# Scan: low-rank products on quarters of the PE array, biases added at eviction, spreads as transposes

## The chip, the cores and the metric

One core of one Trainium2 chip runs the whole program. The metric is device time in microseconds; the median of several runs counts. Engines are named as in the profile: PE (TensorE matmul), PEld (its weight loads), DVE (VectorE), ACT (ScalarE), POOL (GpSimd), SP (SyncE, which issues the DMAs).

## The reference, cut to what matters

Two transformer blocks in float32 on 512 tokens of width 1024, with 256 context tokens ahead of the first. The first block has a bidirectional delta-rule scan over 16 heads of 64 channels. What the change touches is how its rates and decays are made, for both directions, from low-rank columns of the input projection, and two norms:

```
def decay(dw, w0, w2):
    w = -jax.nn.softplus(-(w0 + jnp.tanh(dw) @ w2)) - 0.5
    return jnp.exp(-jnp.exp(heads(w)))

d_f = decay(dwf, p["w0"][0], p["w2"][0]);  d_b = decay(dwb, p["w0"][1], p["w2"][1])
a_f = jax.nn.sigmoid(p["a0"][0] + daf @ p["a2"][0])
a_b = jax.nn.sigmoid(p["a0"][1] + dab @ p["a2"][1])
kk = heads(k * p["k_k"])
kk = kk * lax.rsqrt(jnp.maximum(jnp.sum(kk * kk, -1, keepdims=True), 1e-12))
...
y = ((y - mu) * lax.rsqrt(var + GN_EPS)).reshape(B, T, D_A) * p["lnx_g"] + p["lnx_b"]
```

`dw` and `da` have 64 columns for each direction; `w2` and `a2` are 64 by 1024 for each. Behind the scan come a gated merge, a layer of 16 experts, and a second block of attention.

## The kernel before

`stage_low_rank` makes the tanh of the decay columns (`th`), the rate columns (`da`) and the sigmoid of the gate columns for all 768 tokens. `stage_scan` then loops over eight blocks j of 128 channels (two heads); with its lead-in and drain that is a loop of turns -1 to 8. A turn has three groups of four scan steps (steps 0 to 11 of 64 tokens each: four of context, eight of the sequence), each with five levels of a triangular inverse: (s, l) with s from 0 to 2, l from 0 to 4. In group 0 the scan steps are the last four of block j-1, while the inverse is already that of block j.

Every engine has its own written-out program with the same loop, and a function `beside(j, (s, l, 0 or 1))` that names what other work stands at which place. On PE a place is: the product of the level (L806, often with other products between), the right side of the scan step with the scores of a later step between (L908, L775), `beside(.., 0)`, the solve (L948), the correction (L886, L888), the read-out (L973), `beside(.., 1)`. The fifth level has `correct_last` (L868, L871) instead, which also turns the start of the next group's inverse. Between them ACT negates the right side (L1189) and copies the solved step (L1194), and DVE masks the product (L1484), subtracts the correction (L1495, L1497) and updates the state. All of these products have 64 by 64 weights, so four of them, for two heads and two kinds of operand, lie on different quarters of the 128 by 128 array.

The other work is done for the block b = j+1 or a = j-1: the projections of K, R and V (L727, L723) in pieces, the shift of neighbouring tokens on DVE (L401 to L407 for K's sequence tokens), rates and decays, the lengths of k, and the norm and gate of the finished block. Rates and decays are `rates(b, i)` and `decays(b, i)`: i = 0 and 1 are the two directions over 512 tokens, i = 2 both directions over the 256 context tokens, side by side in one bank. The rate's weights lie in a tile padded with zeros, so that all 128 rows of `da` can be streamed:

```
last = mm(o[:], a2pad[:, i, :], da[:, 0:T], start=True, stop=True)     # L688
last = mm(o[:], w2a[:, i, :], th[:, i, 0:T], start=True, stop=True)    # L701
```

`w2a` has the bias w0 as a 65th row against a row of ones in `th`; a0 is a bias of ACT's sigmoid (L1205 to L1210). They stand at (0,3) and (0,4). Lengths and deviations are found as columns, widened on ACT (L1274, L1392) and spread over the rows by a product with the identity (L749, L1019), six and four of 128 columns a turn.

All this goes through three PSUM banks used in rotation (`Scratch`): `take` on PE waits until the reader of the use three before has finished, `fill` tells the reader, `free` tells PE. SP loads parameters (16 rows, turned into columns by PE, L678), weights of the next block's rates and decays when those of the block before have been used, and the projection weights. POOL makes the start of each inverse (L1422, L1424) after ACT's copy `part_moved` (L1253).

Of the kernel before, what the change touches and what calls it, by code (L numbers as in the profile page):

```python
# [11 lines left out]
P = 128  # L12
# [398 lines left out]
def stage_low_rank(k, hT, w, loaded, th, da, sg, masks):  # L411
# [5 lines left out]
    with ExitStack() as s, nc.Block() as block:  # L417
        z = k.sb("z_low", [P, 3, TA], s)

        @block.gpsimd  # L420
        def _(pool):
            pool.memset(th[HEAD:HEAD + 1], 1.0)

# [21 lines left out]
        def _(act):  # L445
            act.wait_ge(shift_done, 1 * PER)
            for d in range(2):
                act.activation(th[0:HEAD, d, :], z[HEAD * d:HEAD * d + HEAD, 0, :], ACT.Tanh)
# [113 lines left out]
def stage_scan(k, hT, th, da, sg, ya, spare, m, first_chunk, first_loaded, loose):  # L562
# [20 lines left out]
    with ExitStack() as s:  # L583
        wj = first_chunk[:].rearrange("p j n -> p (j n)")[:, 0:3 * KT * P].rearrange("p (j i c) -> p j i c", j=KT, i=3)
        prow = k.sb("prow", [16, P], s)
        pcol = k.sb("pcol", [P, 3, 17], s)
        w2a = k.sb("w2a", [HEAD + 1, 2, P], s)
        a2pad = k.sb("a2pad", [P, 2, P], s)
# [46 lines left out]
        w0 = A["w0"].rearrange("l d (n c) -> n l d c", c=P)  # L635
        w2 = A["w2"][0].rearrange("d r (n c) -> n r d c", c=P)
# [34 lines left out]
        def _(pe):  # L671
            mm = pe.matmul

            def turn_params(j):
                if live(j):
                    pe.wait_ge(S["p_loaded"], 144 * (j + 1))
                    o = sc.take(pe, "par", j)
                    sc.fill(pe.transpose(o[:, 0:16], prow[:], k.ident[0:16, 0:16]), "par", j)  # L678

            def rates(j, i):  # L680
                if not live(j):
                    return
                if i == 0:
                    pe.wait_ge(S["a2_loaded"], 32 * (j + 1))
                    pe.wait_ge(S["zeroed"], 1)
                o = sc.take(pe, "rate", j, i)
                if i < 2:
                    last = mm(o[:], a2pad[:, i, :], da[:, 0:T], start=True, stop=True)  # L688
                else:
                    for d in range(2):  # L690
                        last = mm(o[:, TC * d:TC * d + TC], a2pad[:, d, :], da[:, T:TA], start=True, stop=True)
                sc.fill(last, "rate", j, i)

            def decays(j, i):
                if not live(j):
                    return
                if i == 0:
                    pe.wait_ge(S["w2_loaded"], 32 * (j + 1))
                o = sc.take(pe, "decay", j, i)
                if i < 2:  # L700
                    last = mm(o[:], w2a[:, i, :], th[:, i, 0:T], start=True, stop=True)  # L701
# [326 lines left out]
            def beside(j, at):  # L1028
# [11 lines left out]
                if at == (0, 2, 1):  # L1040
                    project(b, K_X, 3)
# [2516 lines left out]
```

## Time and profile before

| | |
|---|---|
| median of 3 runs | 3083.61 us (3080.73 to 3090.38) |
| span of the profiled execution | 3081.5 us (no other time of that execution is recorded; the median lies 2.1 us above it) |
| PE busy | 2780.4 us, 90% |
| DVE, ACT, POOL busy | 1181.2, 614.0, 255.1 us |
| scan stage | from 84.2 to 964.2 us of the span |
| mean granted clock of PE | 0.968 |

The profile is one execution with the start and the duration of each instruction. A float32 product is recorded as two instructions (two passes), a transpose as one. Ends of products are modelled and lie behind the last column by a latency, so begins are the better ruler. A wait that several things could end is put down to the one that came last.

### The profile page before, as it was taken

The numbers are of one execution on the slowest core, as the hardware profiler recorded it, in microseconds if no ns is written. First come the engines' busy times: TensorE is split into PE (matmuls) and PEld (weight loads), VectorE is DVE, ScalarE is ACT, GpSimd is POOL, SyncE is SP. The second block draws the span as 40 slices with busy tenths as digits, with TensorE's granted clock in tenths as the row PEclk, the third lists the DMA queues.
The fourth block names the chain that finished last, engine by engine and source line by source line (L and its number), as shares of the span: only waits on it lengthen the run. The fifth ranks groups of instructions, "written<-read, shape, count | busy, mean of one in ns | idle before, by whom it ended". The sixth has DMA issues, their size and how long they took to land. (4 is left out here: it accounts for less than half of the span.)

```text
span 3081.5 us, 69351 instructions
## 1 busy us (share of the span) xinstructions
PE 2780.4 (90%) x31022; PEld 1511.3 (49%) x31022; DVE 1181.2 (38%) x2615; ACT 614.0 (20%) x1260; POOL 255.1 (8%) x285
## 2 busy tenths in 40 slices
PE   6799999999988999997988989889886999899998
PEld 3476677667764444443433433333333455455553
DVE  3455565566553673154022022021113244423333
ACT  3232333233321010001000000000002344322322
POOL 1211221121110000001000000000000111110000
PEclk9899999999999999998999999999998999999999
DMA  5100000000004873266999999999994410042210
GB/s 175 46 19 12 26 26 20 12 26 26 5 32 142 297 270 113 82 237 250 427 430 430 430 430 431 430 431 430 430 430 191 144 53 25 15 119 62 61 41 28
DMA packets 192412, 561.11 MB, mean 182 GB/s; under 512 B 32140, under 2 KB 119714, under 8 KB 167558
## 3 DMA queue, kind: packets, MB, share of 16 engines
q1 hardware_dynamic: 192134, 556.90, 46.2%
q8 instruction: 236, 3.87, 0.5%
q14 instruction: 42, 0.34, 0.0%
HBM read 554.32 MB, written 2.27 MB: 181 GB/s over the span
## 5 line engine op out<-in xcount | busy, mean ns | idle before, releaser
L2213 PE MATMUL bank<-arena,xe 128*64 128x512 f32 x1024 | 346.9, 605 | 36.1 <-DMA gates<-in_exp_w_dram 22.6
L727 PE MATMUL bank<-arena 128*128 128x512 f32 x384 | 205.0, 655 | 13.8 <-DVE vj L1545 7.9
L2213 PEld LDWEIGHTS bank<-arena,xe 128*64 128x64 f32 x1024 | 107.9, 139 | 186.7 <-issue 174.9
L3234 PE MATMUL bank<-arena 128*128 128x512 f32 x384 | 175.8, 605 | 3.7 <-PEq L78 3.7
L2213 PE MATMUL bank<-arena,hidT 128*64 128x512 f32 x512 | 171.6, 599 | 1.9 <-DMA gates<-in_exp_w_dram 1.7
L2663 PE MATMUL bank<-arena 128*128 128x512 f32 x320 | 147.8, 612 | 8.1 <-ACT arena L2824 8.1
L2213 PE MATMUL bank<-mg_ring,xe 128*64 128x512 f32 x256 | 119.3, 621 | 23.4 <-DMA u<-in_exp_w_dram 23.4
L2213 PE MATMUL bank<-ys,xe 128*64 128x512 f32 x256 | 114.3, 600 | 26.6 <-DMA arena<-in_exp_w_dram 26.6
L2437 DVE TENSOR_TENSOR x<-x,bank 128x512 f32<-128x512 f32 x64 | 43.7, 686 | 239.6 <-PE bank L2251 239.6
L1484 DVE TENSOR_TENSOR pm<-bank,m_level 128x512 f32<-128x512 f32 x120 | 82.8, 690 | 122.4 <-PE bank L806 121.3
L2213 PE MATMUL bank<-u,xe 128*64 128x512 f32 x256 | 119.7, 623 | 0.0
L2213 PE MATMUL bank<-gates,xe 128*64 128x512 f32 x256 | 118.1, 616 | 0.0
L886 PE MATMUL bank<-pm,XT 64*64 64x32 f32 x3072 | 107.0, 220 | 9.6 <-DVE pm L1484 7.8
L888 PE MATMUL bank<-XT,pm 64*64 64x32 f32 x3072 | 110.8, 222 | 2.0 <-issue 1.9
L3234 PEld LDWEIGHTS bank<-arena 128*128 128x128 f32 x384 | 70.7, 192 | 84.4 <-issue 84.4
L806 PEld LDWEIGHTS bank<-X,px 64*64 64x64 f32 x2560 | 86.0, 135 | 47.6 <-DVE XT L1497 24.0
L806 PE MATMUL bank<-X,px 64*64 64x64 f32 x2560 | 98.6, 224 | 10.0 <-DVE XT L1497 6.4
L886 PEld LDWEIGHTS bank<-pm,XT 64*64 64x64 f32 x3072 | 99.5, 136 | 14.5 <-DVE pm L1484 10.6
L2430 DVE TENSOR_TENSOR hid<-hid,bank 128x512 f32<-128x512 f32 x32 | 19.8, 683 | 226.3 <-PE bank L2213 226.3
L2443 DVE TENSOR_TENSOR ex_y<-bank,gt_row 128x512 f32<-128x512 f32 x16 | 10.3, 687 | 246.9 <-PE bank L2213 246.9
L727 PEld LDWEIGHTS bank<-arena 128*128 128x128 f32 x384 | 69.0, 202 | 71.8 <-issue 59.6
L2663 PEld LDWEIGHTS bank<-arena 128*128 128x128 f32 x320 | 60.8, 196 | 83.1 <-issue 74.3
(539 smaller groups left out, 5638.1 us busy)
## 6 DMA issues: line engine op xcount, KB each, us to landing
arena<-in_exp_w_dram SPq DMA_DIRECT2D x96, 2048.0 KB, 27.4
gates<-in_exp_w_dram SPq DMA_DIRECT2D x24, 2048.0 KB, 30.4
ys<-in_exp_w_dram SPq DMA_DIRECT2D x24, 2048.0 KB, 26.7
mg_ring<-in_exp_w_dram SPq DMA_DIRECT2D x24, 2048.0 KB, 26.7
u<-in_exp_w_dram SPq DMA_DIRECT2D x24, 2048.0 KB, 31.2
ws_w<-in_ada_w_dram SPq DMA_DIRECT2D x40, 1024.0 KB, 5.3
arena<-in_odd_w_in_dram SPq DMA_DIRECT2D x32, 512.0 KB, 3.9
arena<-in_w_in_dram SPq DMA_DIRECT2D x24, 512.0 KB, 3.9
```

Source lines behind the costliest of these rows:

```text
L727: last = mm(PROJ[:], wj[:, c, i, :], hT[:, c, 0:T], start=(c == 0), stop=(c == KT - 1))
L806: last = mm(INV[c, cs(q)], part(4 * g + q // 2, q % 2, 0, 0)[h], X[h, (j * GROUPS + g) % 2, q, :], start=True, stop=True)
L886: mm(into(INV, h, q), XT[c, g, q, :], blocks(pm[c, q, :], b, 0), start=True, stop=True)
L888: last = mm(into(INVT, c, q), pm[c, q, :], blocks(XT[c, g, q, :], b, 1), start=True, stop=True)
L1484: tt(pm[:], INV[:].rearrange("p (q t) -> p q t", q=8), m["level"][:, l, :].unsqueeze(1).to_broadcast([P, 8, HEAD]), ALU.mult).then_inc(S[" ...
L2213: r[e] = mm(out[a, :], lhs[j][:, a], w[:, j, 512 * c:512 * c + 512], start=(first and j == 0), stop=(last and j == len(lhs) - 1), skip_gro ...
L2430: dve.tensor_tensor(hid[:, f, :], hid[:, f, :], bank[4 + f][:], ALU.mult).then_inc(S["hid_made"], 1)
L2437: dve.tensor_tensor(x1[:, n, c], x1[:, n, c], bank[scatter_bank(q, o)][:], ALU.add).then_inc(S["added"], 1)
L2443: dve.tensor_tensor(y[:, c], bank[4 + h][:], row[:, c], ALU.mult).then_inc(S["y_moved"], 1)
L2663: last = mm(o[:], w[:, c, i, :], hT[:, i, :], start=(i == 0), stop=(i == KT - 1))
L3234: last = mm(o[:], w[:, i, t, :], hT[:, t, :], start=(t == 0), stop=(t == KT - 1))
```

## The change

Rates: the two directions' weights lie in one tile `a2j` without padding, direction d in the rows of half d. For each direction and half of the channels there is one product of 64 rows and 64 columns. `from_low_rank` issues four of them for a pair of banks: first direction d into channel half d, for both, then into the other halves. Decays go the same way, with `th` as 128 rows by 768 tokens; their bias w0 becomes a parameter column (18 rows in place of 16) and is added by ACT's sigmoid. Context tokens of a rate and of the other direction's decay make one such pair (`context_of`). The blocks are placed at (0,2,0), (0,3,0), (0,4,0) and (0,4,1) on PE, and the sigmoids on ACT at (0,2,1), (0,3,0), (0,3,1), (0,4,0) and (0,4,1). The spreads of lengths and deviations become transposes. Two memsets on POOL go; one tanh stands for two.

```
             def from_low_rank(j, pair):
+                banks = [sc.take(pe, name, j, 2 * context + d) for name, d, context in pair]
+                for c in range(2):
+                    for (name, d, context), o in zip(pair, banks):
+                        w, low = (a2j, da) if name == "rate" else (w2j, th)
+                        half = H[c ^ d]
+                        out, tokens = (o[half, 0:TC], low[H[d], T:TA]) if context else (o[half, :], low[H[d], 0:T])
+                        last = mm(out, w[H[d], half], tokens, start=True, stop=True)
+                        if c:
+                            sc.fill(last, name, j, 2 * context + d)
+            def both_directions(j, name):
+                if live(j):
+                    weights_ready(j, name)
+                    from_low_rank(j, ((name, 0, 0), (name, 1, 0)))
+            def context_of(j, d):
+                if live(j):
+                    from_low_rank(j, (("rate", d, 1), ("decay", 1 - d, 1)))
...
                     for t in range(4 * i, min(4 * i + 4, NT)):
-                        last = mm(o[:, (t - 4 * i) * P:(t - 4 * i + 1) * P], sqj[:, t * P:t * P + P], k.ident[:], start=True, stop=True)
+                        last = pe.transpose(o[:, (t - 4 * i) * P:(t - 4 * i + 1) * P], sqj[:, t * P:t * P + P], k.ident[:])
...
-                    last = mm(o[:, t * P:t * P + P], ysq[:, t * P:t * P + P], k.ident[:], start=True, stop=True)
+                    last = pe.transpose(o[:, t * P:t * P + P], ysq[:, t * P:t * P + P], k.ident[:])
...
                 if at == (0, 2, 1):
                     project(b, K_X, 3)
+                if at == (0, 2, 0):
+                    both_directions(b, "rate")
                 if at == (0, 3, 0):
-                    rates(b, 0)
+                    both_directions(b, "decay")
                 if at == (0, 3, 1):
-                    rates(b, 1)
-                    rates(b, 2)
                     to_tokens(j, "B", 0)
                 if at == (0, 4, 0):
+                    context_of(b, 0)
                     to_tokens(j, "K", 0)
-                    decays(b, 0)
                 if at == (0, 4, 1):
+                    context_of(b, 1)
                     center(a)
-                    decays(b, 1)
-                    decays(b, 2)
                     project(b, K_V, 0)
...
                 load(prow[14:16, :], a0[j], "p_loaded")
+                load(prow[16:18, :], w0[j], "p_loaded")
...
-                load(w2a[0:HEAD], w2[j], "w2_loaded")
-                load(w2a[HEAD:HEAD + 1], w0[j], "w2_loaded")
+                for d in range(2):
+                    load(w2j[H[d], :], w2[j, d], "w2_loaded")
...
             def decay(j, i):
...
+                d = i % 2
+                z = o[:, 0:TC] if i >= 2 else o[:]
+                steps = slice(0, CTX_STEPS) if i >= 2 else slice(CTX_STEPS, STEPS)
+                sc.free(f(sums[:, d, steps, 1:], by_steps(z[:, ::-1] if d else z), ACT.Sigmoid, bias=col(j, 16 + d)), "decay", j, i)
...
+                if at == (0, 2, 1):
+                    rate(b, 0)
+                    rate(b, 1)
                 if at == (0, 3, 0):
-                    rate(b, 0)
+                    decay(b, 0)
                 if at == (0, 3, 1):
                     part_moved(j, 1)
-                    rate(b, 1)
-                    rate(b, 2)
+                    decay(b, 1)
                     tokens(j, "B", 0)
                 if at == (0, 4, 0):
+                    rate(b, 2)
+                    decay(b, 3)
                     tokens(j, "K", 0)
                     copy_y(a)
-                    decay(b, 0)
                 if at == (0, 4, 1):
                     x0(j, 1)
+                    rate(b, 3)
+                    decay(b, 2)
                     centered(a)
-                    decay(b, 1)
-                    decay(b, 2)
```

## Rows read from the trace of the kernel before

**Rows 1.** Windows: length, busy us (x instructions) of PE, PEld, DVE, ACT, POOL; clock; DMA.
```profile
333.50:435.00 101.50, 96.56 (x2739) 69.53 (x2736) 58.58 (x121) 33.64 (x68) 17.85 (x15) 0.98 0.07 19
...
964.20:1412.00 447.80, 422.41 (x1956) 198.34 (x1956) 220.12 (x360) 35.57 (x66) 10.93 (x7) 0.97 0.57 206
```

**Rows 2.** PE in order of time, one turn: start, us from first to last end, what, count.
```profile
373.58 1.13 PE L688 MATMUL bank<-da,a2pad 128*128 128x512 f32 x2
...
376.01 1.12 PE L688 MATMUL bank<-da,a2pad 128*128 128x512 f32 x2
...
377.93 0.97 PE L791 MATMUL bank<-m_id,bt 64*64 64x64 f32 x26
378.69 0.27 PE L806 MATMUL bank<-X,pc 64*64 64x64 f32 x2
...
380.65 1.13 PE L701 MATMUL bank<-th,w2a 65*128 65x512 f32 x2
381.70 0.25 PE L868 MATMUL bank<-XT,pm 64*64 64x32 f32 x2
...
382.79 1.13 PE L1000 MATMUL bank<-arena,m_center 128*128 128x512 f32 x2
383.76 1.02 PE L701 MATMUL bank<-th,w2a 65*128 65x512 f32 x2
...
385.48 1.89 PE L723 MATMUL bank<-arena 128*128 128x256 f32 x8
```

**Rows 3.** PE in order of time, right side and scores of step (0,3).
```profile
372.94 0.28 PE L775 MATMUL bank<-qr,kt 64*64 64x128 f32 x2
372.95 0.28 PE L908 MATMUL bank<-Z,qr 64*64 64x64 f32 x4
...
373.07 0.23 PE L908 MATMUL bank<-Z,qr 64*64 64x64 f32 x2
373.15 0.28 PE L775 MATMUL bank<-qr,bt 64*64 64x128 f32 x2
```

**Rows 4.** PE in order of time, end of the scores and solve of step (0,2).
```profile
367.70 0.39 PE L775 MATMUL bank<-qr,kt 64*64 64x128 f32 x4
368.28 0.33 PE L948 MATMUL bank<-x,XT 64*64 64x64 f32 x4 [0.19 <-ACT x L1189]
```

**Rows 5.** DVE in order of time, mask and end of the update of (0,3).
```profile
372.88 0.69 DVE L1484 TENSOR_TENSOR pm<-bank,m_level 128x512 f32<-128x512 f32 x1 [2.02 <-PE bank L806]
...
376.99 0.41 DVE L1497 TENSOR_TENSOR XT<-XT,bank 128x256 f32<-128x256 f32 x1
```

**Rows 6.** ACT and POOL in order of time, (0,3) and (0,4).
```profile
373.51 0.28 ACT L1189 ACTIVATE x<-bank 128x128 f32<-128x128 f32 x1 [4.46 <-PE bank L908]
373.81 1.28 ACT L1205 ACT_TABLE_LOAD   x1
...
375.98 1.27 ACT L1253 ACTIVATE XT<-px 64x512 f32<-64x512 f32 x2
...
378.67 1.28 POOL L1424 TENSOR_TENSOR XT<-XT,m_id 128x512 f32<-128x512 f32 x1
...
382.93 0.60 ACT L1259 ACTIVATE X<-bank 128x512 f32<-128x512 f32 x1 [0.52 <-PE bank L871]
```

**Rows 7.** PE and ACT in order of time at the spreads; an early window with transposes.
```profile
422.10 1.60 PE L749 MATMUL bank<-ident,x 128*128 128x128 f32 x12
...
424.42 0.27 ACT L1194 ACTIVATE x<-bank 128x128 f32<-128x128 f32 x1
...
424.76 0.25 PE L973 MATMUL bank<-x 64*64 64x64 f32 x1
...
33.62 1.96 PE L376 MATMUL bank<-ident,xt 128*128 128x128 f32 x16
...
30.00:35.40 5.40, 5.06 (x75) 3.56 (x73) 1.42 (x3) 3.70 (x9) 0.00 (x0) 1.00 1.04 386
```

**Rows 8.** SP's DMA issues at the start of the scan stage.
```profile
85.69 0.25 SPq L1127 DMA_DIRECT2D prow<-in_a_dram  x1
```

More of the change, by code:

```diff
@@ L418, in stage_low_rank @@
         z = k.sb("z_low", [P, 3, TA], s)
-        @block.gpsimd
-        def _(pool):
-            pool.memset(th[HEAD:HEAD + 1], 1.0)
         @block.tensor
@@ L446, in _ @@
             act.wait_ge(shift_done, 1 * PER)
-            for d in range(2):
-                act.activation(th[0:HEAD, d, :], z[HEAD * d:HEAD * d + HEAD, 0, :], ACT.Tanh)
+            act.activation(th[:], z[:, 0, :], ACT.Tanh)
             act.wait_ge(shift_done, 2 * PER)
@@ L675, in turn_params @@
                 if live(j):
-                    pe.wait_ge(S["p_loaded"], 144 * (j + 1))
+                    pe.wait_ge(S["p_loaded"], 160 * (j + 1))
                     o = sc.take(pe, "par", j)
[L678 to L701, printed above, removed]
-                else:
-                    for d in range(2):
-                        last = mm(o[:, TC * d:TC * d + TC], w2a[:, d, :], th[:, d, T:TA], start=True, stop=True)
-                sc.fill(last, "decay", j, i)
+                    sc.fill(pe.transpose(o[:, 0:18], prow[:], k.ident[0:18, 0:18]), "par", j)
@@ new lines, in weights_ready, with from_low_rank @@
+            def weights_ready(j, name):
+                pe.wait_ge(S[{"rate": "a2_loaded", "decay": "w2_loaded"}[name]], 32 * (j + 1))
+            def from_low_rank(j, pair):
+                banks = [sc.take(pe, name, j, 2 * context + d) for name, d, context in pair]
[7 more added lines that the diff above has]
+                            sc.fill(last, name, j, 2 * context + d)
@@ L1161, in _ @@
                     params(b)
-                    sc.settled(sp, "rate", b - 1, 2)
+                    sc.settled(sp, "rate", b - 1, 3)
                     rate_weights(b)
@@ L1215, in decay @@
                     return
-                z = sc.read(act, "decay", j, i)
+                o = sc.read(act, "decay", j, i)
                 if i == 0 and j:
@@ L1279, in blend @@
                 if live(j):
-                    sc.settled(act, "rate", j, 0)
-                    sc.settled(act, "rate", j, 1)
-                    sc.settled(act, "rate", j, 2)
-                    f(kt[:], ra[:], ACT.Identity, scale=col(j, 10), bias=col(j, 16)).then_inc(S["t1_done"], 1)
+                    for i in range(4):
+                        sc.settled(act, "rate", j, i)
+                    f(kt[:], ra[:], ACT.Identity, scale=col(j, 10), bias=col(j, 18)).then_inc(S["t1_done"], 1)
             of_seg = (slice(0, CTX_STEPS), slice(CTX_STEPS, STEPS))
@@ L3510, in two_block_program @@
             with ExitStack() as scan:
-                th = k.sb("th", [HEAD + 1, 2, TA], scan)
+                th = k.sb("th", [P, TA], scan)
                 da = k.sb("da", [P, TA], scan)
```

42 lines of the change are left out of this document (13 added, 29 removed).

## The prediction

> **What bounds the kernel now.** First the windows, for what each stretch is worth: the same work of the scan loop comes back every 101.5 us (one turn, one of eight column blocks), and in such a window PE is busy 97 us while the next engine, DVE, is busy 59 and ACT 34 [rows 1]. So a steady turn is as long as PE's own program, with the hops to ACT and DVE hidden behind the projections that stand between the steps. That makes PE time worth something, but only where no hop shows up as the cover shrinks; so I went on to PE's order of time through one turn, to find the places of the products that change [rows 2], and then to DVE, ACT and POOL at the same places [rows 5, 6].
>
> The reader should see in rows 2 that the low-rank products stand in four blocks of a turn, back to back with their neighbours: 373.58, 376.01 to 377.93, 380.65 to 381.70, and 383.76 to 385.48. From begin to next begin they take 1.05 (the first by the third, which has the same size), 1.92, 1.05 and 1.72 us, 5.74 in all. The last block has products of 512, 256 and 256 columns, each recorded as two passes: 1.72 us is four passes of 512 columns, 0.43 each. The blocks that follow 64 by 64 work pay some 0.1 to 0.2 more.
>
> **The change, part by part.** The profile's span is 3081.5 us; the median of the runs is 3083.6, so 2.1 lie around it. I reckon savings inside the span and take them off the median.
>
> *The quarter products.* For 512 columns of both directions the new code issues four 64 by 64 products on four different quarters of the array: (rows of d, columns of d) for both d, then the two crossed ones. Every product is still two passes. If each quarter runs by itself, a block is two passes, 0.87 us; if only two quarters run together, four, 1.73. The trace has the answer for neighbours of that kind: L775 (128 columns, the two straight quarters) begins passes at 372.94 and, two further on, at 373.15; between them L908 (64 columns, the crossed quarters) begins its own at 372.95 and 373.07 [rows 3]. L775 goes on at about 0.11 us for 128 columns, that is 0.43 for 512, the full rate of the wide products, and is not slowed by the other. So all four quarters stream at once. And the L908 pass at 373.07 belongs to a product that stands in the program behind the L775 product whose second pass begins at 373.15: the quarters don't wait for each other's turn. I take 0.87 for a 512-column block of four products and 0.43 for a 256-column block, 2.6 a turn; the upper bound, everything in turn, would be 3.44 and 1.72.
>
> The Trainium skill (page "TensorE: Matmul & The Clock Gate", Part 3, The mechanism) says the opposite of the overtaking: matmuls start and end in strict program order. By that order the second pass of the first product would hold up all that follow. Rows 3 disagree for short passes; what it would make of the time is the third rival.
>
> Now the places, in a turn whose numbers are those of rows 2 to 6.
> - Step 2 of the first group (0,2): the block for both rates comes in ahead of the solve. There PE idles 0.19 us for ACT today; the scores' last pass begins 0.11 after 367.70 and ends about 367.92, the solve begins at 368.28 [rows 4]. With 0.87 in between it begins at 368.8: 0.5 late, and all of the next step with it. On ACT the table load of 1.28 us and two sigmoids, under 3 us together, come behind the solved copy, where ACT idles 4.46 us before the next negation at 373.51 [rows 6]: they cost nothing, and would cost what they overrun.
> - Step 3: both decays (0.87) take the place of one rate (1.05): the solve is 0.3 late. Then the 1.92 us of L688 and L691 are gone, and only the turning of B (L791, about 0.95) stands before the next product. Here cover is lost: between mask and update DVE runs the three shift instructions of K [rows 5]. From mask begin at 372.88 to the update's end at 377.40 is 4.5 us, after which the product could begin at 377.47; it begins at 378.69 [rows 2], 1.2 late, because of PE. After the change DVE is last: 0.5 late from step 2 less 1.2 gives 0.7 early, with PE idle some 0.9 us. So of the 1.92 removed about half turns into a wait for L1497.
> - Step 4: the decay block of 1.05 becomes 0.43 (one rate, one decay, context): 1.35 early at correct_last (L868). What it also waits for is POOL's start of the next inverse, which ACT's part_moved begins (375.98) and which ends at 379.95 [rows 6]. Part_moved stays behind the solved copy, which keeps its time, so POOL is done near 380.0 and L868 wants to begin at 380.35: 0.35 to spare.
> - After L868: 1.72 becomes 0.43, but center (L1000) now takes the bank that ACT's x0 copy frees. That copy ends 1.8 us after L868 began (381.70 to 382.93 + 0.60, rows 2 and 6), so center begins near 382.3, 0.5 early instead of 0.9, with PE idle 0.3; queued behind it are the context projection and the next group's first product, and for these DVE and ACT wait. With the 1.72 gone behind it the context projection begins 2.2 early. I take 2.1 us a turn, the rest as a margin for banks taken two at a time.
>
> Seven turns carry such blocks (the eighth has no next block): 14.7 us.
>
> *The transposes.* L749's six spreads are twelve passes in 1.60 us, the last one's 0.27 included, 0.12 apart [rows 7]; the deviation's four (L1019) are eight of the same size. Existing transposes of the same size (L376) are recorded once each, 16 in 1.96 us with the last one's 0.27: 0.11 apart. So each saves one pass. For L1019, a projection stands ahead and the solve behind, and no ACT or DVE work is late: 4 x 0.11 = 0.44 us in each of eight turns, 3.5 us. For L749 the 0.66 is lost: ACT runs the blend (L1283) between its negation and its solved copy, which begins with no idle time before it at 424.42 and takes 0.27; PE's read-out (L973) at 424.76 waits for that copy, not for the spread. I take 0; the other end is 0.66 x 7 = 4.6.
>
> The Trainium skill (same page, Part 4, PE-mode transpose) says that a transpose does not count as activity for the clock, so that PE may fall to its slow level. By that a spread at 1.2 GHz would give back what it saves, 3.5 us less. The trace disagrees: in the stretch with the last of the L376 transposes the granted clock is 1.00 [rows 7], the level of 2.4 GHz, and they keep 0.11 us apart.
>
> *The start and small edits.* One more parameter load on SP's queue (0.25 to 0.3 us, like the one of a0) stands ahead of the taps and the K columns, for which PE waits: 0.3 later [rows 8]. The same 5.7 us of products stand there with nothing beside them; after the change they are 2.6 and, with three banks, waits for ACT's sigmoids, which I put at 2.3 (four of 0.6, the size of rows 6's copies). Net 0.5 us gained, between -0.3 and 2.8. One tanh in place of two: it belongs to the first of three groups of columns, and its stage ends with the third's sigmoid: 0. POOL's memsets stand beside other work: 0. SP's wait for the last reader of the rate weights moves from (0,3) to (0,4); behind it stand the decay weights and the next projections' weights, needed half a turn or more later, and SP's next wait, for the context projection, ends later still: 0.
>
> Sum: 14.7 + 3.5 + 0.5 = 18.7, so 3083.6 - 18.7 = 3065. The scan ends in a barrier, and the stages behind it begin their loads after it (PE 422 of 448 us busy in the next, rows 1), so the gain stays whole.
>
> **The rivals.**
> 1. *Two quarters at a time, as the code's pairs are written.* For it: both pairs read the same rows of the array; no row shows 512-column quarters. Against it: rows 3. Blocks are 1.73 and 0.87: the rates make the solve 1.4 late; at the K shift DVE and PE come out together 0.15 late; the 256 blocks give back 0.2 and 0.9. 1.0 early a turn: 7 + 3.5 + 0.5 = 11, 3073.
> 2. *Cover gone nowhere.* The same quarters, but PE is never kept waiting (the crossed quarters begin while the scores still stream, DVE and ACT find their work earlier). Then the whole removed time counts: 5.74 - 2.6 = 3.1, with 0.44 and 0.66 for the transposes 4.2 a turn, 29 us: 3054. Against it: rows 5 to 7, where the next link is plain.
> 3. *Strict order.* The eight passes go in five slots of 0.43, 2.15 us a block (1.07 for context). The solve is 1.8 late, step 3's next product 1.0, and the last block brings the turn to 0.25 late; the deviation's 0.44 pays for it. 3082, no change. The skill's order rule gives this; rows 3 speak against it.
> 4. *Slower: the quarters run one after another.* The place is the new block at (0,2); the price is eight passes, 3.44 us, where 0.87 is reckoned; it decides from about 2.2 us a block, above which the turn is longer than now. For it: the products of one row half read the same tokens and write one bank. Against it: L908 and L775 write two banks from both halves with no such delay. 10.3 us a turn for 5.74, less what DVE's wait swallows: 4.1 late, 7 x 4.1 - 3.5 + 3 at the start: 3112.
>
> **How the numbers follow.** Forecast 0.62, rival 1 0.14, rival 2 0.07, rival 3 0.10, rival 4 0.07. The forecast's own range is 3060 to 3070 by the margins of its steps. The range given, 3054 to 3078, takes in rival 2 and rival 1 and the spread of the runs, and leaves out 3 and 4. Faster by over 0.3% (9.3 us, about what a measurement of this kernel tells from no change): the forecast, rival 2 and most of rival 1, 0.77. Within 0.3%: rival 3 and the rest of rival 1, 0.15. Slower: 0.08.
>
> **What would show it.** In the profile after: a 512-column block with all eight pass records begun within about 0.5 us and the solve 0.9 us behind the block's begin (rival 1: 1.7; rival 3: 2.2; rival 4: 3.4). At the product behind the K shift, PE idle near 0.9 us for DVE's XT. Center waiting for ACT's X copy, some 0.3. L749 with six records and L973 behind it still waiting for ACT. Turns of about 99.0 us in place of 101.5. The forecast is wrong if the blocks are short and the turn is still 101.5 long: then another link that I have not seen paces it.

## The result, and the profile after

The changed kernel took 3071.6 us (median of 6 runs, 3069.5 to 3078.2) beside 3084.0 for the kernel before on the same chip: a ratio of 0.9952, 95% interval 0.9938 to 0.9967. Measured a second time in experiment 1 it was 3067.5 beside 3088.0, 0.9942 (0.9922 to 0.9961). The forecast of 3065 is a ratio of 0.9940; it lies in both intervals, at the edge of the first. So the kernel is faster by some 0.5%: by 12.4 us in the first comparison and by 20.5 in the second, where 18.7 were forecast. The medians alone therefore establish no shortfall. But the spans of the two profiled executions differ by 13.3 us only, and the question of the experiments is where the other 5 us of this pair went. As far as the traces show, it lies in no step of the change.

The profiled execution after took 3070.0 us, its span 3068.2, 13.3 us less than the span before. The windows of the kernel after first (length, busy us and instructions of PE, PEld, DVE, ACT, POOL, granted clock, DMA): three stretches of about one turn, then turns 0 to 6 as a whole, then the stretch of the next stage.

```profile
328.40:430.10 101.70, 93.40 (x2781) 68.67 (x2779) 59.65 (x125) 33.83 (x68) 17.84 (x15) 0.98 0.08 21
...
631.80:733.60 101.80, 93.71 (x2783) 68.41 (x2780) 59.94 (x125) 33.72 (x68) 17.83 (x15) 0.97 0.07 20
733.60:831.80 98.20, 92.71 (x2786) 67.98 (x2783) 62.45 (x125) 33.72 (x68) 18.82 (x15) 1.00 0.05 14
...
151.01:850.51 699.50, 649.53 (x19182) 475.81 (x19182) 421.51 (x857) 232.08 (x464) 126.78 (x105) 0.98 0.07 20
...
949.48:1397.30 447.82, 422.67 (x1956) 198.16 (x1956) 219.64 (x356) 35.58 (x66) 10.45 (x7) 0.97 0.57 206
```

PE is busy some 93 us a turn instead of 96.6 [rows 1], but two of these turns are as long as before; only the third, at a clock of 1.00, has the length that was forecast, or less. The same window over turns 0 to 6 of the kernel before, from its first mask of turn 0 to that of turn 7:

```profile
150.36:866.33 715.97, 679.93 (x19136) 492.57 (x19136) 423.87 (x856) 231.11 (x464) 127.98 (x105) 0.98 0.07 19
```

PE's busy time fell by 30.4 us over seven turns and their length by 16.5; the mean turn takes 99.9 us instead of 102.3. The next stage is as long as before [rows 1].

Now the places that the prediction named, in order of time (start, us from first to last end, what, count, and in brackets the idle time ahead and what ended it): the quarters in turn 3 of the kernel after, and the spread of the lengths in turn 4:

```profile
465.98 0.28 PE L768 MATMUL bank<-qr,kt 64*64 64x128 f32 x2
465.99 0.65 PE L686 MATMUL bank<-da,a2j 64*64 64x512 f32 x2
466.09 0.28 PE L768 MATMUL bank<-qr,kt 64*64 64x128 f32 x2
466.20 1.02 PE L686 MATMUL bank<-da,a2j 64*64 64x512 f32 x6
466.90 0.34 PE L941 MATMUL bank<-x,XT 64*64 64x64 f32 x6
...
476.07 0.27 PE L799 MATMUL bank<-X,pc 64*64 64x64 f32 x2 [0.83 <-DVE XT L1482]
...
480.30 1.10 PE L993 MATMUL bank<-arena,m_center 128*128 128x512 f32 x2 [0.32 <-ACT X L1243]
...
617.54 0.87 PE L742 MATMUL bank<-ident,x 128*128 128x128 f32 x6
...
618.31 1.67 ACT L1266 ACTIVATE kt<-ra,pcol 128x1536 f32<-128x1536 f32 x1
619.87 0.28 ACT L1186 ACTIVATE x<-bank 128x128 f32<-128x128 f32 x1
620.20 0.45 PE L966 MATMUL bank<-x 64*64 64x64 f32 x8 [0.50 <-ACT x L1186]
```

The block of both rates begins at 465.99 and the solve (L941) at 466.90, 0.91 us later, and so it is in all twelve such blocks, of rates and decays, in turns 1 to 6. The eight passes begin within 0.64 us (0.5 forecast), two of them while the scores (L768) still stream. Two quarters at a time would have taken 1.7 us, so all four run at once [rows 2 to 4]. The page "TensorE: Matmul & The Clock Gate" of the Trainium skill (Part 3, The mechanism) has products begin in strict program order. The trace disagrees: L686 passes at 465.99 again begin ahead of L768 passes at 466.09 that stand before them in the program. The product behind the K shift waits 0.83 us for DVE (0.9 forecast), the centering 0.32 for ACT's x0 copy (0.3 forecast), the spread of the lengths has six records, 0.87 us instead of 1.60, and the read-out behind it waits for the copy that stands behind ACT's blend, as forecast [rows 7].

So the steps happened in kind as described. I then took the time between successive masks (L1469, one for each (s, l) of a turn) in both traces, turn by turn. Some slots change by the same amount in nearly every turn: from (0,2) to (0,3) +0.33 us, then -1.23 and -1.63 in the next two, and -0.45 at (1,1), where the deviations are spread. Others jump by 0.5 to 3.6 us between turns, in both kernels. In the traces two things stand behind these jumps.

*Dry spells.* At some places PE waits for nothing that has a semaphore. The waits of PE around one of them, kernel after (what waited, for what, us, times, longest):

```profile
PE bank L720 <- issue: 2.5, 1, 2.5
```

The DMA queues of the same kernel from 711.0 to 711.3 (packets, MB, share):

```profile
q8 instruction: 1, 0.02, 20.0%
```

The profile calls it issue; PE stood still from 711.01 to 713.41, and one transfer of the instruction queue, 16 KB, began at 711.17. I numbered PE's records (products and weight loads, waiting ones too) from the start of each trace of this study. From the first mask to the last there are 302 such gaps over 0.25 us in fourteen traces, 242 us in all, and every one stands at a number with the same remainder by 256. I read them as the ends of the pieces in which PE's program is fetched. The transfers bear this out: between the first and the last mask of the kernel after there are 170 such ends and 170 transfers of the instruction queue, and in all 302 gaps PE goes on 1.2 to 1.6 us after a transfer has ended. (Mostly that transfer begins ahead of the gap; the one above begins inside because the gap is so long.) The Trainium skill has such a rule: by the page "Runtime: NRT & Kernel Launch" (Instruction fetch mechanics) instructions come in 16 KiB blocks of 256 and the cost of crossing a boundary is mostly hidden. The traces agree on the 256 and on "mostly": of some 22 boundaries in a turn two or three show, but those cost 8 to 18 us in seven turns.

*The clock.* In some turns the granted clock falls to 0.50, 1.2 GHz, at step (2,3), behind a stretch in which PE waited. The windows from the mask of (2,3) to the next turn's first mask, turns 2 and 5 of the kernel after:

```profile
434.70:450.48 15.78, 15.01 (x313) 0.89 0.07 17
...
738.20:752.70 14.50, 14.08 (x321) 1.00 0.08 21
```

The same work takes 15.8 us at a mean of 0.89 and 14.2 to 14.5 at 1.00: about 1.5 us for each fall.

### The profile page after: what moved, and what is told of

Same layout as the page of the kernel before. It is cut to its first block and busy times, and to the rows that moved or that the text cites. A ratio compares the mean times of both kernels' runs of the same rounds, so it can differ in the third digit from the quotient of the medians.

```text
span 3068.2 us, 69469 instructions
## 1 busy us (share of the span) xinstructions
PE 2749.8 (90%) x31070; PEld 1491.4 (49%) x31070; DVE 1179.1 (38%) x2615; ACT 614.2 (20%) x1259; POOL 252.3 (8%) x283
## 5 line engine op out<-in xcount | busy, mean ns | idle before, releaser
L1469 DVE TENSOR_TENSOR pm<-bank,m_level 128x512 f32<-128x512 f32 x120 | 82.9, 691 | 116.9 <-PE bank L799 115.9
L879 PE MATMUL bank<-pm,XT 64*64 64x32 f32 x3072 | 108.4, 220 | 13.1 <-DVE pm L1469 10.4
L3219 PEld LDWEIGHTS bank<-arena 128*128 128x128 f32 x384 | 70.9, 192 | 84.4 <-issue 84.4
L799 PEld LDWEIGHTS bank<-X,px 64*64 64x64 f32 x2560 | 86.5, 136 | 48.3 <-issue 21.3
L879 PEld LDWEIGHTS bank<-pm,XT 64*64 64x64 f32 x3072 | 101.1, 137 | 17.7 <-DVE pm L1469 13.1
L799 PE MATMUL bank<-X,px 64*64 64x64 f32 x2560 | 99.1, 225 | 11.3 <-DVE XT L1482 5.7
L720 PEld LDWEIGHTS bank<-arena 128*128 128x128 f32 x384 | 69.2, 202 | 74.3 <-issue 62.3
L881 PEld LDWEIGHTS bank<-XT,pm 64*64 64x64 f32 x3072 | 101.0, 137 | 2.6 <-issue 2.6
```

Source lines behind the costliest of these rows:

```text
L720: last = mm(PROJ[:], wj[:, c, i, :], hT[:, c, 0:T], start=(c == 0), stop=(c == KT - 1))
L799: last = mm(INV[c, cs(q)], part(4 * g + q // 2, q % 2, 0, 0)[h], X[h, (j * GROUPS + g) % 2, q, :], start=True, stop=True)
L879: mm(into(INV, h, q), XT[c, g, q, :], blocks(pm[c, q, :], b, 0), start=True, stop=True)
L881: last = mm(into(INVT, c, q), pm[c, q, :], blocks(XT[c, g, q, :], b, 1), start=True, stop=True)
L1469: tt(pm[:], INV[:].rearrange("p (q t) -> p q t", q=8), m["level"][:, l, :].unsqueeze(1).to_broadcast([P, 8, HEAD]), ALU.mult).then_inc(S[" ...
L3219: last = mm(o[:], w[:, i, t, :], hT[:, t, :], start=(t == 0), stop=(t == KT - 1))
```

## The experiments

All times are beside runs of the kernel before on the same chip. The theories, as the expectations call them: **A**, the shortfall is dry spells that the change's code meets more often; **B**, it is luck of the execution; **C**, the steps of the turn were mis-sized and fetching has no part; later **D**, the clock at (2,3) decides, and it falls when PE has idled there in one piece; **E**, the steps are right, and where the boundaries fall decides the rest, by dry spells and clock.

**1. The changed kernel, unaltered.**

> The changed kernel, unaltered, profiled once more. Theory A (the gain fell short of the forecast because TensorE more often ran dry of instructions: the gaps without a semaphore behind a 16 KB instruction transfer, 21.4 us of them over 250 ns in the scan after, 15.4 us before): if they belong to places in the code, the same gaps come back in the same turns, near 21 us in all, and the scan takes 864.9 us within 1. Theory B (they are luck of one execution): other places, a sum anywhere from 12 to 24 us, and the scan shorter or longer by just that. Theory C (no fetch has a part in it, the steps of the turn were mis-sized): the sum may be anything, and the scan stays at 864.9 us.

3067.5 us. Most gaps over 0.25 us came back at the same records, but with other sizes: 15.9 us instead of 21.4 from the first mask to the last. A falls in the form that I had put down: over turns 0 to 6 the kernel before and this execution have 12.1 us of gaps each. Places belong to the code, sizes to the execution. Yet turns 0 to 6 took 702.0 us, more than the 699.5 of the first profile, whose gaps were larger, so B alone doesn't do either; the clock fell at (2,3) in six turns instead of five.

**2. Shifted by 64 records.**

> The changed kernel with 16 more tiny matrix products of the identity on TensorE while it waits for the first parameters (it idles 8.5 us there), which shifts all its later instructions against the 16 KB pieces in which they are fetched. A: the gaps come at other places, their sum differs from 21.4 us by several us, and the scan's length follows it one to one; the slots that the change itself moved stay as after ((0,3) to (0,4) -1.2 us against before, (0,4) to (1,0) -1.6). B: as A for the sum, but with no more difference to the changed kernel than two executions of it have. C: the scan stays at 864.9 us whatever the gaps.

```
+                    for _ in range(16 if j == 0 else 0):
+                        mm(PROJ[0:18, 0:18], k.ident[0:18, 0:18], k.ident[0:18, 0:18], ...)
                     pe.wait_ge(S["p_loaded"], 160 * (j + 1))
```

3066.0 us, not to be told from experiment 1. The gaps moved to other lines, as A and B say, still at the same remainder; the change's own slots stayed ((0,3) -1.23, (0,4) -1.5 in the median). Turns 0 to 6 took 698.6.

**3. The transposes alone.**

> The kernel before with only the two spreads (lengths and deviations) made by transposes. The forecast's term: 0.44 us in each of 8 turns at the product behind the deviations, nothing at the lengths: 3.5 us, about 3080.4 us against 3084, slot (1,1) to (1,2) shorter by 0.45 and the other slots as before. A: that and the difference in gaps. Rival (the transposes are hidden or their gain is lost at the next wait): slot (1,1) as before, 3084 us.

```
-                        last = mm(o[:, ...], sqj[:, t * P:t * P + P], k.ident[:], start=True, stop=True)
+                        last = pe.transpose(o[:, ...], sqj[:, t * P:t * P + P], k.ident[:])
```
(and the same in the spread of the deviations)

3080.1 us beside 3088.0, 0.9980 (0.9967 to 0.9992). Slot (1,1) is 0.45 shorter in turns 1 to 6, and the slot of the lengths' spread, (2,0), shows no steady change, as forecast. The measured 7.9 is more than the 3.5 forecast; in the profiled execution the clock fell at (2,3) in three turns instead of five, which would give some 3 us more. That is one profile; the rest stays open.

**4. The products alone.**

> The changed kernel with the two spreads back as products with the identity: quarters, bias at eviction and the new places alone. The forecast's terms: 14.7 us in the turns and 0.5 at the start, 3068.8 us; what the trace after shows of the slots without (1,1) and of a start that gained nothing: some 2.6 to 2.9 us in each of 7 turns, 18 to 20 us less the added gaps of fetching. A: about 3074 to 3076 us with gaps near 21 us, less with fewer. C: 3075 us with no relation to the gaps.

The reverse edit in the changed kernel. 3064.2 us, 0.9927 (0.9907 to 0.9948): with less of the change, at least as fast as all of it. Turns 0 to 6 took 692.1 us, with about the gaps of experiment 1 (11.8 us beside 12.1), so neither A nor C holds. What differs is the clock: it fell at (2,3) in one turn of seven. This kernel happens to have 5632 PE records a turn, 22 times 256, where the changed kernel has 5612: its boundaries fall at the same code in every turn, and one of them at the right side of step (2,2). There DVE is the bound, so that a gap costs nothing (the slot (2,2) takes 7.4 us with the gap and without it); but it cuts PE's idle time in two. PE's waits in turn 3 around that place, products alone:

```profile
PE bank L901 <- issue: 1.0, 1, 1.0
PE bank L941 <- ACT x L1181: 0.4, 1, 0.4
```

and the kernel after, turn 2 at the same step (433 to 437):

```profile
PE bank L879 <- DVE pm L1469: 1.7, 1, 1.7
PE bank L941 <- ACT x L1181: 0.4, 1, 0.4
```

Without the gap PE comes early to the correction (L879) and idles there 1.7 us in one piece. That gave D.

**5. The products alone, shifted by 128 records.**

> The kernel with the products alone, shifted by 32 tiny products at the start (128 TensorE records). It has exactly 5632 TensorE records a turn, 22 times 256, so the place where the stream of instructions can run dry is the same in every turn, and one of these places was the right side of step (2,2), where VectorE is the bound and a dry spell costs nothing but cuts the idle time before the correction of (2,3) in two. Theory D (the granted clock decides: it falls to 0.50 at (2,3) when TensorE has idled in one piece there, 1.4 us a turn): shifted away, the idle piece before that correction is 1.75 us in every turn, the clock falls there in at least 4 of 7 turns instead of 1, (2,3) and (2,4) take 15.8 us together instead of 14.4, and the scan is 5 to 9 us longer, 3069 to 3073 us. Theory A (only the sum of the dry spells counts): the scan moves by the difference of that sum, a few us in either direction, the clock is as before the shift. Theory B (luck): 3064 us within 3.

The edit of experiment 2 with 32. 3061.3 us, 0.9921 (0.9906 to 0.9935). The premise was wrong: the boundary did not leave step (2,2), it moved to its product (L799; L801 in this run, whose lines lie two further down), and again PE idled in two pieces there and the clock fell in one turn of seven. So this tells nothing against D and nothing for it.

**6 and 7. Useless work in the idle time.**

> The changed kernel with one product of 128x128 by 128x512 more in each turn, of no use, into the bank of the second correction, between the solve and the correction of step (2,3), where TensorE idles for 1.75 us. D: the idle piece falls to 0.9 us, the granted clock stays at 1.00 there in most turns, (2,3) and (2,4) take 14.2 to 14.5 us instead of 15.8, and the kernel gains 4 to 8 us though it does more work: 3062 to 3066 us. A and B: no gain, and up to 0.9 us lost in a turn in which a dry spell falls into (2,2): 3068 to 3072 us.

> As the one before with two such products, 1.7 us, so that the idle piece is gone in a turn without a dry spell. D: the clock stays at 1.00 in all turns but those in which a long dry spell precedes; (2,3) and (2,4) near 14.2 us; but 0.5 to 1 us is lost in turns with a dry spell in (2,2): 3060 to 3066 us, like one product within 2. A and B: 3070 to 3075 us.

```
                             solve(sj, n + l)
+                            if (s, l) == (2, 3) and live(j):
+                                for _ in range(1):
+                                    mm(INVT[:], k.ident[:], sg[:], start=True, stop=True)
                             correct(j, s, l)
```

3065.9 and 3063.1 us, 0.9930 (0.9913 to 0.9948) and 0.9925 (0.9911 to 0.9939). At the place itself D's forecast came true. The diff is that of experiment 6; experiment 7 has two such products. The same stretch, turn 2, with one:

```profile
435.40:449.57 14.17, 13.43 (x313) 1.00 0.08 19
```

In turns 1 to 6 it takes 14.2 us (with two products 14.3 to 14.9) and the clock stays at 1.00. But the gain over the turns was 4 us with one product and 7 with two against experiment 1, and against the first profile after 1.5 and 4; the medians are not to be told from the changed kernel's. In the first of the two a gap of 2.8 us and one of 1.9 fell into step (1,3), and the clock fell behind them instead.

**8. Three waits of the change removed.**

> The changed kernel with three small moves that take away the waits that its own trace shows: VectorE's shift of the new keys one place later, behind the update of (0,3) (TensorE waits 0.83 us at the product behind it); the centering ahead of the context products on TensorE and ScalarE (0.28 us); the blend one place later, behind the spread of the lengths (0.5 us at the read-out of (2,0)). If the terms of the turn add up as forecast: (0,3) and (0,4) shorter by 1.1 together, (2,0) and (2,1) by up to 0.5, 1.1 to 1.6 us in each of 7 turns, 8 to 11 us: 3057 to 3061 us beside 3068 for the changed kernel. Rival (each wait removed is followed by the next, the moved work standing in front of the following mask): the slot after each loses what the slot before gains, 3066 to 3070 us. The clock at (2,3) is not touched: it falls in 4 to 6 of 7 turns as before.

```
+                    center(a)
                     context_of(b, 1)
-                    center(a)
...
+                if at == (2, 0, 1):
                     blend(b)
-                if at == (2, 0, 1):
...
-                if at == (0, 3, 0):
+                if at == (0, 3, 1):
                     shift(b, K_X)
```
(and ScalarE's centered ahead of its context sigmoids)

3070.3 us, no gain. The rival holds. Beside experiment 1, slots (0,3) and (0,4) together are 0.02 us shorter in the mean, (2,0) is 0.7 longer and (2,1) 0.7 shorter. VectorE in order of time shows why, step (0,3) of this kernel:

```profile
475.74 0.41 DVE L1482 TENSOR_TENSOR XT<-XT,bank 128x256 f32<-128x256 f32 x1
476.07 0.75 DVE L401 TENSOR_SCALAR kj<-bank,pcol 128x512 f32<-128x512 f32 x1
476.85 0.75 DVE L404 SCALAR_TENSOR_TENSOR kj<-bank,pcol,kj 128x511 f32<-128x511 f32 x1
477.64 0.75 DVE L407 SCALAR_TENSOR_TENSOR kj<-bank,pcol,kj 128x511 f32<-128x511 f32 x1
478.42 0.69 DVE L1469 TENSOR_TENSOR pm<-bank,m_level 128x512 f32<-128x512 f32 x1
```

The update no longer waits behind the shift, but the next mask does, and begins the moment the shift is done. The centering, moved ahead, waits 0.3 us for copy_y (L1295), which makes its input, instead of for x0. So these moves bring none of the lost cover back: the moved work of DVE and ACT stands in front of the next link.

**9, 10 and 11. The same work at chosen places.** From the gaps seen so far I knew, for each place of a turn, whether a boundary there shows. Five tiny products a turn in PE's idle time at (2,3) bring the changed kernel to 5632 records, so that the places stay fixed, and tiny products at the start choose them. Eight a turn do the same, within a record, for the kernel before. At the start there are 9 in experiment 9, 51 in 10, and 21 in experiment 11, the kernel before. (Lines in the rows of these runs lie two to five further down than in the kernels that they come from.)

```
+                            if (s, l) == (2, 3) and live(j):
+                                for _ in range(5):
+                                    mm(INVT[0:18, 0:18], k.ident[0:18, 0:18], k.ident[0:18, 0:18], ...)
...
+                    for _ in range(9 if j == 0 else 0):
+                        mm(PROJ[0:18, 0:18], k.ident[0:18, 0:18], k.ident[0:18, 0:18], ...)
```

> The changed kernel with five tiny products of no use a turn, in TensorE's idle time ahead of the correction of step (2,3), and nine at the start. They bring its TensorE records to 5632 a turn, 22 times 256, and set the 22 places of a turn at which the stream of instructions can run dry: by the gaps seen so far around each place, at 0.6 us a turn on the path and about 1 us in step (2,2), where it is hidden and splits the idle time. Theory E (the change does what was forecast of its own steps, and where these places fall decides the rest, by dry spells and by the clock that falls at (2,3)): a turn near 97.4 us, turns 0 to 6 together 680 to 688 us (after 699.5, again 702.0), the clock at 1.00 at (2,3) in most turns, 3046 us within 6. Rival B (luck of executions): as the changed kernel, 3066 to 3071 us.

> The same with 51 tiny products at the start instead of nine: the 22 places fall where the gaps have been longest, at steps (0,0), (1,3) and (2,0), 2.8 us a turn, and none behind the middle of (2,2). E: the idle piece ahead of the correction of (2,3) is 1.4 us or more (less the 0.3 us of the tiny products) in every turn and the clock falls there in most; a turn near 100.8 us, turns 0 to 6 together 700 to 710 us, 15 to 25 us more than with nine: 3063 to 3072 us. B: the same as with nine.

> The kernel before with eight tiny products a turn at the same place and 21 at the start: 5631 records a turn, the places at which the stream can run dry as harmless as in the first of these three (0.4 us a turn on the path, 1 us hidden in (2,2)). E: a turn near 100.1 us instead of 102.3, 12 to 20 us less than the kernel before, 3065 to 3073 us; and the difference to the changed kernel at equal places is what the change is worth by itself, 17 to 23 us beside the 18.7 forecast. B: 3084 to 3088 us, as the kernel before.

3066.7 us with 9 (0.9944, 0.9923 to 0.9966), 3080.2 with 51 (0.9990, 0.9976 to 1.0004), 3083.9 for the kernel before (1.0003, 0.9989 to 1.0017). The first two differ in nothing but 42 tiny products ahead of the scan, and their intervals don't touch: 13.5 us, as much as the whole change measured at first. The tiny products take no time of their own on the path: the first mask comes at 150.2 us in experiment 10 and at 152.0 in experiment 9. So where code falls among its 256s is worth that here. The two traces show a part of it: the one of experiment 10 is of its fastest execution, 6.2 us over that of experiment 9, with turns 0 to 6 10.0 us longer. In experiment 10 the gaps came where they were expected, at (0,0) of six turns and (1,3) of all seven, 17.9 us in turns 0 to 6 where experiment 9 has 3.9 outside step (2,2). PE's waits from 341 to 442, about one turn of experiment 10:

```profile
PE bank L881 <- DVE pm L1474: 1.6, 2, 1.4
PE bank L883 <- issue: 1.0, 1, 1.0
...
PE bank L801 <- issue: 0.9, 1, 0.9
```

The windows from (2,3) in turns 2 and 3 of the same kernel:

```profile
434.10:449.87 15.77, 14.95 (x312) 0.89 0.07 17
535.20:549.36 14.16, 13.45 (x313) 1.00 0.07 20
```

E's amounts did not come out as put down: experiment 9 is 20 us above its forecast of 3046, experiment 10 8 above the top of its range, and experiment 11 11 to 19 above its own. The totals of 9 and 11 are those that B had put down, so the places that I took for good gained nothing over the unaltered kernels; what speaks against B is the difference between 9 and 10, put at 15 to 25. And D fell. PE idled 1.4 us in one piece at (2,3) in all seven turns of experiment 10, but the clock fell in five; the two rows show one turn of each kind. In experiment 11 a gap stood in (2,2) in every turn, the longest idle piece ahead of the correction was 0.4 us, and the clock fell in all seven, three of them here:

```profile
439.10:454.89 15.79, 15.79 (x337) 0.89 0.07 19
541.30:557.06 15.76, 15.54 (x333) 0.89 0.06 16
644.10:659.82 15.72, 15.72 (x337) 0.89 0.07 19
```

What decides the clock at (2,3) these runs don't settle. It is not the idle piece alone. In experiment 11 the stretches at 0.50 begin 102.40 us apart each time, while the masks of (2,3) come 102.0 to 102.9 us apart; that the fall also hangs on when in time the step comes would fit this, but was not tried by itself.

**12. Taking the best of it.**

> The changed kernel with the lengths spread by products again (their spread gained nothing) and the deviations by transposes (0.45 us a turn at the product behind them), two tiny products a turn ahead of the correction of (2,3) and 29 at the start, so that a turn has 5632 TensorE records and the places at which the stream can run dry lie 20 records behind those of the products alone shifted by 32, out of the start of step (1,4), where that kernel lost 0.8 us in a turn. Theory E: slot (1,1) 7.98, slot (1,4) near 4.7 instead of 6.2, a turn of 97.8 to 98.8 us, turns 0 to 6 together 684 to 690 us (that kernel 691.9), 3053 to 3060 us. Rival (the clock at (2,3) and the places elsewhere take it back, and they can't be set from here): 692 to 700 us for the turns, 3061 to 3068 us.

```
-                        last = pe.transpose(o[:, ...], sqj[:, t * P:t * P + P], k.ident[:])
+                        last = mm(o[:, ...], sqj[:, t * P:t * P + P], k.ident[:], start=True, stop=True)
```
(lengths only; with 2 tiny products a turn and 29 at the start, as in experiment 9)

3056.7 us beside 3084.7, 0.9921 (0.9904 to 0.9938): the fastest median, and below the changed kernel's two measurements of 0.9952 and 0.9942, though the intervals meet. Turns 0 to 6 of the profiled execution, its fastest, all at full clock:

```profile
151.61:839.71 688.10, 647.00 (x19252) 477.46 (x19252) 428.44 (x856) 231.30 (x464) 131.81 (x105) 1.00 0.07 20
```

Slot (1,1) came as expected (7.98), (1,4) did not: 5.8 in the median instead of 4.7, since the boundary had only moved to its later products. Another boundary shows at the right side of (2,0) in every turn, with a gap of 0.24 us in five of the seven, and that slot takes 6.3 to 6.6 us where the kernel before and the changed kernel have 5.7 in their undisturbed turns: 4.9 us in seven turns. Most of what it has over the changed kernel is place and clock, and by experiments 9 and 10 an edit ahead of it can move that.

**The sum of all.** For each kernel's profiled execution the length of turns 0 to 6, less the gaps over 0.25 us, less the time that the granted clock took away (half of each stretch at 0.50). The last column is what is left:

| kernel | turns 0 to 6 | gaps | clock | falls at (2,3) | left |
|---|---|---|---|---|---|
| before | 716.0 | 12.1 | 11.9 | 5 of 7 | 691.9 |
| 3, transposes alone | 709.7 | 12.3 | 5.1 | 3 | 692.3 |
| 11, before at chosen places | 712.9 | 7.9 | 11.9 | 7 | 693.1 |
| after | 699.5 | 15.3 | 13.7 | 5 | 670.6 |
| 1, after again | 702.0 | 12.1 | 17.1 | 6 | 672.9 |
| 2, shifted by 64 | 698.6 | 10.6 | 15.4 | 7 | 672.7 |
| 6, one useless product | 698.0 | 14.8 | 11.9 | 1 | 671.2 |
| 7, two | 695.3 | 14.0 | 6.8 | 1 | 674.5 |
| 8, three waits moved | 702.2 | 14.7 | 17.1 | 5 | 670.5 |
| 9, good places | 692.1 | 11.8 | 5.1 | 2 | 675.2 |
| 10, bad places | 702.2 | 17.9 | 10.2 | 5 | 674.1 |
| 4, products alone | 692.1 | 11.8 | 3.4 | 1 | 676.9 |
| 5, shifted by 128 | 691.9 | 13.4 | 1.7 | 1 | 676.8 |
| 12, deviations by transposes | 688.1 | 11.4 | 0.0 | 0 | 676.7 |

Lengths that lie between 688 and 716 come down to three levels, each within 5 us: 692.4 for the kernels with the old products, 672.7 for those with all of the change, 676.8 without the transposes of the lengths or of both. The sum is rough: a gap in (2,2) is taken off though it is hidden, a fall counts 1.7 us where the lengths show about 1.5, and experiment 3 should lie 3 us below the kernel before by slot (1,1) and doesn't. That experiment 12 doesn't lie lower would come from the gap of 0.24 us in (2,0), too short for the table: less those 4.9 us it would stand near 672, and by the table too the lengths' transposes would then be worth nothing.

## Why the prediction was right, and where it missed

*The quarters.* Right: a block of 512 columns holds the solve up by 0.91 us (0.87 forecast). Rivals 1, 3 and 4, which needed 1.7, 2.2 and 3.4, are out.

*The turn's four places.* Right in kind and in order. Slot (0,2) is 0.33 us longer instead of 0.5, (0,3) 1.23 shorter where 1.2 were forecast, the step in which half the removed time was to turn into a wait for the K shift; behind (0,4) the turn is 0.33 - 1.23 - 1.63, 2.53 us early where 2.1 were taken. The margin that I had kept for banks taken two at a time was not needed: 17.7 us in seven turns instead of 14.7. Experiment 8 shows that moving the shift, the centering and the blend by one place doesn't bring the lost cover back; other orders were not tried.

*Rival 2, no cover lost.* Its 4.2 us a turn is what PE's busy time fell by (30.4 over seven turns), and not what the time fell by. Busy time removed and time gained were two numbers here, as forecast.

*The transposes.* Right: 0.45 at the deviations, seen in six of the eight turns, and nothing steady at the lengths, in the changed kernel and in experiment 3. That transposes by themselves bring the clock down shows nowhere: with them alone it fell less often than before.

*The start.* Wrong. I had forecast 0.5 us gained; the first mask came 0.65 us later, at 151.01 instead of 150.36. Half of that stood ahead of the scan already (its first DMA issues at 84.57 instead of 84.25). The rest is the added load: SP's issues after, and PE's first product with the K columns:

```profile
86.31 0.25 SPq L1119 DMA_DIRECT2D prow<-in_w_dram  x1
86.61 0.88 SPq L1119 DMA_DIRECT2D prow<-in_shift_conv_dram  x3
87.53 0.39 SPq L1119 DMA_DIRECT2D arena<-in_w_in_dram  x1
...
91.56 2.08 PE L720 MATMUL bank<-arena 128*128 128x512 f32 x2 [2.69 <-DMA arena<-in_w_in_dram]
```

The taps' issue comes 0.30 behind the place it would have had [rows 8], as forecast; the 0.8 that the shorter products were to give back did not come. One profile can't fix this term: in the fourteen traces the first mask lies anywhere from 150.2 to 154.8.

*The sum.* The steps as measured make 17.7 + 0.45 x 8 - 0.65, 20.7 us, two more than forecast. The profiles show 13.3 of them. The step that failed is the one that I had taken for granted: that a turn's stalls and clock stay as they were. From the table, turns 0 to 6 lost 21.3 us of their own, and got 3.2 back in gaps and 1.8 in clock (a length of -16.5, which the rounded terms make -16.3); turn 7 is 2.4 us longer, with 2.9 more in gaps, the start 0.65, the later stages 0.2. The prediction's own sign of being wrong, short blocks and a turn still 101.5 us long, came true in single turns (101.7 and 101.8), not in their mean. Between the kernels at chosen places (experiments 9 and 11) the medians differ by 17.3 us and turns 0 to 6 by 20.8, of which the table leaves 17.9 to the change; experiment 11's trace is of its slowest execution. So all these sizes of the change, 17 to 21 us, and the second comparison's 20.5 lie near the 18.7 forecast, and the first comparison's 12.4 would be that size less what places and clock took. That the code's place can do this is shown by experiments 9 and 10; that it did so in that very comparison, in that amount, is read from one profile each, and the spread between executions could have done it too.

*The range.* 3054 to 3078 held both measurements; it was made from the unknown prices of the steps, and held them for a reason that I had not thought of, which is luck. By its total the first measurement, 3071.6, lies outside the forecast's own 3060 to 3070 and nearer to rival 1's 3073 than to 3065; only the trace tells the two apart.

## What to carry to other kernels

When an engine's program is fully unrolled and is the path, work out a change from the slots between fixed marks of several turns, not from two totals: slots that move by the same amount in each turn are the change, slots that jump are gaps and clock. Before a difference of half a per cent is put down to an edit, run the same work once more with some instructions of no use ahead of it; here that alone moved up to 13.5 us (experiments 9 and 10), and less than 3 in experiments 2 and 5. And a wait that a faster engine uncovers is worth removing only if the work behind it doesn't stand in front of the next link.

## What the runs showed of the hardware that I had not expected

- PE ran dry at the ends of pieces of 256 of its records: 302 gaps over 0.25 us in fourteen traces, up to 2.8 us, every one at the same remainder, and PE went on 1.2 to 1.6 us after a transfer of the instruction queue had ended; the places come back from one execution to the next, the sizes don't (21.4 and 15.9 us for one kernel).
- The granted clock fell to 0.50 at one step in none to seven of seven turns of kernels whose work there is the same, at 1.5 us each, and with one or two useless products in PE's idle time it stayed up there in turns 1 to 6 (14.2 to 14.9 us instead of 15.8), without a gain that the medians could tell.
- Two kernels that differ by 42 tiny products ahead of the loop take 3066.7 and 3080.2 us.
